# Cutting the mix inputs by tile of tokens and the mix weights by row: a hybrid attention and expert block on one core

## The edit

In the mix stage the attention outputs are no longer cut in eight copies of one 128-row group by all 1,024 tokens, but in sixteen of four groups by one tile of 128 tokens, first the FoX half and then the sliding-window half, whose subtractions stand between the first four evictions. In the last eight products VectorE takes the turned tile ahead of the eviction instead of behind it, and the splits of the next weights move from unit 2 of eight to unit 4. In FoX attention each of the four whole-block splits becomes four rows of 512 columns, the copies behind units 3, 5, 6 and 7 and the subtractions behind units 9, 11, 13 and 15 of every sixteen.

```diff
+        def split_hi_row(act, n, k):
+            if k == 0:
+                act.wait_ge(s_raw[n % RING], raw_done[n])
+                act.wait_ge(s_used, n - RING + 1)
+            w = sub_width(n)
+            ins = act.activation(whi[n % RING][:, k, 0:w], raw[n % RING][:, k, 0:w], ACT.Copy)
+            if k == HK - 1:
+                ins.then_inc(s_hi, 1)
+
+        def split_lo_row(dve, n, k):
+            if k == 0:
+                dve.wait_ge(s_hi, n + 1)
+            w = sub_width(n)
+            ins = dve.tensor_tensor(wlo[n % RING][:, k, 0:w], raw[n % RING][:, k, 0:w],
+                                    whi[n % RING][:, k, 0:w].bitcast(f32), ALU.subtract)
+            if k == HK - 1:
+                ins.then_inc(s_lo, 1)
...
+        HI_UNITS, LO_UNITS = (3, 5, 6, 7), (9, 11, 13, 15)
...
                     for u in range(N_UNITS):
-                        if u % 8 == 2 and u // 8 < RING:
-                            split_hi(act, N_PROJ + u // 8)
...
+                        if u % 16 in HI_UNITS:
+                            split_hi_row(act, N_PROJ + u // 16, HI_UNITS.index(u % 16))
...
                     for u in range(N_UNITS):
-                        if u % 8 == 2 and u // 8 < RING:
-                            split_lo(dve, N_PROJ + u // 8)
                         normalise(u)
...
+                        if u % 16 in LO_UNITS:
+                            split_lo_row(dve, N_PROJ + u // 16, LO_UNITS.index(u % 16))
...
-                    for k in range(KT):
-                        act.activation(T_hi[:, k, :], token_major[:, k, :], ACT.Copy).then_inc(s_T_act, 1)
+                    for ks in (FOX_K, SWA_K):
+                        for t in range(TT):
+                            act.activation(T_hi[:, ks, tile_cols(t)], token_major[:, ks, tile_cols(t)],
+                                           ACT.Copy).then_inc(s_T_act, 1)
...
-                    for k in range(KT):
-                        dve.wait_ge(s_T_act, k + 1)
-                        dve.tensor_tensor(T_lo[:, k, :], token_major[:, k, :], T_hi[:, k, :].bitcast(f32),
-                                          ALU.subtract).then_inc(s_T_dve, 1)
+                    def cut(part, t):
+                        ks = SWA_K if part else FOX_K
+                        dve.wait_ge(s_T_act, part * TT + t + 1)
+                        dve.tensor_tensor(T_lo[:, ks, tile_cols(t)], token_major[:, ks, tile_cols(t)],
+                                          T_hi[:, ks, tile_cols(t)].bitcast(f32), ALU.subtract).then_inc(s_T_dve, 1)
+
+                    for t in range(TT):
+                        cut(0, t)
+                    for u in range(4):
+                        unit(u)
+                        for t in (2 * u, 2 * u + 1):
+                            cut(1, t)
...
-                    for u in range(N_MIX):
-                        if u % TT == 2:
+                    for u in range(4, N_MIX):
+                        if u % TT == 4:
                             for n in splits_after[u // TT]:
                                 split_lo(dve, n)
-                        unit(u)
                         if u >= LAST_MIX + 2:
                             take("mix", u - LAST_MIX - 2)
+                        unit(u)
...
                         if t == 0:
                             pe.wait_ge(s_lo, n0 + 1)
-                            pe.wait_ge(s_T_dve, KT if kind == "swa" else FW // P)
+                        if u < 2 * TT:
+                            pe.wait_ge(s_T_dve, u + 1)
                         unit(u)
```

More of the change, by code:

```diff
@@ L1197, in job @@
                 return 2 * turns.index((kind, t))
+            FOX_K, SWA_K = slice(0, FW // P), slice(FW // P, KT)
+            N_CUT = 2 * TT
             with nc.Block() as block:
@@ L1292, in take @@
                             j = job(kind, t) + g
-                            dve.wait_ge(s_T_act, KT + j + 1)
+                            dve.wait_ge(s_T_act, N_CUT + j + 1)
                             dve.tensor_tensor(T_lo[:, g * 4:g * 4 + 4, tile_cols(t)],
@@ L1304, in unit @@
                         if kind == "fox":
-                            if half == 0 and t == 0:
-                                dve.wait_ge(s_T_dve, KT)
+                            if half == 0:
+                                dve.wait_ge(s_T_dve, TT if t < FW // P else N_CUT)
                             dve.tensor_tensor(dst, mix_bank(u), side[u % SIDE][:, :], ALU.mult).then_inc(s_o3, 1)
@@ L1411, in transposes @@
                             if j >= 2:
-                                pe.wait_ge(s_T_act, KT + j - 1)
-                                pe.wait_ge(s_T_dve, KT + j - 1)
+                                pe.wait_ge(s_T_act, N_CUT + j - 1)
+                                pe.wait_ge(s_T_dve, N_CUT + j - 1)
                             for k in range(4):
@@ L1433, in logits_of @@
                     def logits_of(t):
-                        pe.wait_ge(s_T_dve, KT + job("h2", t) + 2)
+                        pe.wait_ge(s_T_dve, N_CUT + job("h2", t) + 2)
                         if t == 0:
@@ L1466, in _ @@
                         if t < TT:
-                            pe.wait_ge(s_T_dve, KT + job("mix", t) + 2)
+                            pe.wait_ge(s_T_dve, N_CUT + job("mix", t) + 2)
                             if t == 0:
```

## What the kernel has to compute

```python
h = _rmsnorm(hres, norm1_gain[l])
proj = jnp.matmul(h, w_in[l])
fq, fk, fv, flog, sq, sk, sv, ga, gb = jnp.split(proj, cuts, axis=-1)
...
o_a = _fox_attention(_pad_front(fq), _pad_front(fk), _pad_front(fv), _pad_front(log_f))   # 8 heads of 64
o_b = _swa_attention(_pad_front(sq), _pad_front(sk), _pad_front(sv), swa_sinks[l], slopes) # 8 heads of 64
...
mix = jax.nn.sigmoid(ga) * jnp.matmul(o_a, w_fox_out[l]) + jax.nn.sigmoid(gb) * jnp.matmul(o_b, w_swa_out[l])
hres = hres + jnp.matmul(mix, w_out[l])
h2 = _rmsnorm(hres, norm2_gain[l]).reshape(B * L, D_MODEL)
hres = hres + _moe(h2, w_router[l], b_router[l], w_up[l], b_up[l], w_down[l], b_down[l]).reshape(B, L, D_MODEL)
```

## The kernel as it stood

| what | value |
|---|---|
| time, median of 3 runs | 2613.96 us (2605.72 to 2624.93) |
| time of the profiled execution | 2614.18 us, its span 2612.4 us |
| busy: PE / DVE / ACT / POOL | 93% / 65% / 48% / 11% |
| mean granted TensorE clock | 0.964 of full speed |
| granted clock from 840 to 850 us, and from 920 to 970 us | 0.66, and 0.93 |
| one whole-block split: ACT copy, DVE subtraction, 128x2048 | 1.90 us, 2.29 us |
| one DVE eviction of 128x512 in the mix stage; one subtraction of the take | 0.69 us; 0.68 us |

### One profiled run, no edit

The page is one execution under the profiler, slowest core; times in us unless marked ns, Lnnn a source line. Parts: engine busy times, 40 slices in busy tenths (PEclk is TensorE's granted clock), DMA queues, the critical chain, the costliest instruction groups (busy, mean ns, idle before and its releaser), DMA issues.

```text
span 2612.4 us, 44326 instructions
## 1 busy us (share of the span) xinstructions
PE 2437.6 (93%) x15950; PEld 1892.0 (72%) x15951; DVE 1696.0 (65%) x2249; ACT 1266.4 (48%) x1545; POOL 284.7 (11%) x181
## 2 busy tenths in 40 slices
PE   5999999799996979699999999999999999999997
PEld 4877787566665758567777777777777777777775
DVE  5341400045578445768787787789979997788776
ACT  4232311134457023446565565576656665556555
POOL 1000000000000100012112012111102111121211
PEclk9899999879999999799999999999999999999998
DMA  6122211400001423369698797699969997788768
GB/s 203 50 71 88 89 63 49 162 27 18 18 25 62 144 76 118 129 212 357 226 330 294 245 324 270 229 372 369 345 226 380 359 321 242 273 309 315 265 229 284
DMA packets 236709, 533.35 MB, mean 204 GB/s; under 512 B 15259, under 2 KB 33979, under 8 KB 236507
## 3 DMA queue, kind: packets, MB, share of 16 engines
q1 hardware_dynamic: 195472, 455.83, 48.1%
q0 software_dynamic: 18352, 57.95, 8.7%
q10 hardware_dynamic: 22811, 18.58, 2.2%
HBM read 486.74 MB, written 45.57 MB: 204 GB/s over the span
## 4 chain that ended last, share of the span: by engine, by line
PE 35%; DVE 11%; issue 7%; ACT 2%; DMA 2%; DVEq 1%; ACTq 0%; POOL 0%; SPq 0%; POOLq 0%
PE psum L258 8%; PE psum L259 8%; PE psum L260 8%; PE psum L2032 5%; DVE wlo L1895 4%; DVE mlo L1895 2%; PE psum L1986 2%; DMA raw<-w_up_dram 2%; ACT mhi L1742 1%; PE psum L2009 1%; PE psum L2016 1%; DVE up_part L1910 1%; DVE gate_part L1901 1%; DVE gate_part L1906 1%; DVEq L1599 1%
## 5 line engine op out<-in xcount | busy, mean ns | idle before, releaser
L1895 DVE TENSOR_TENSOR wlo<-raw,whi 128x2048 fp32r<-128x2048 f32 x256 | 585.0, 2285 | 116.7 <-ACT whi L1742 114.7
L1742 ACT ACTIVATE whi<-raw 128x2048 fp32r<-128x2048 f32 x256 | 487.4, 1911 | 192.4 <-DMA raw<-w_up_dram 152.0
L1895 DVE TENSOR_TENSOR mlo<-mraw,mhi 128x2048 fp32r<-128x2048 f32 x128 | 292.5, 2285 | 62.0 <-ACT mhi L1742 62.0
L258 PE MATMUL psum<-whi,xT_hi 128*128 128x512 f32 x768 | 311.7, 406 | 0.0
L259 PE MATMUL psum<-wlo,xT_hi 128*128 128x512 f32 x768 | 305.6, 398 | 0.0
L260 PE MATMUL psum<-whi,xT_lo 128*128 128x512 f32 x768 | 305.4, 398 | 0.0
L1742 ACT ACTIVATE mhi<-mraw 128x2048 fp32r<-128x2048 f32 x128 | 241.5, 1913 | 22.4 <-DMA mraw<-w_down_dram 20.7
L258 PE MATMUL psum<-whi,hT_hi 128*128 128x512 f32 (+3 forms) x600 | 235.8, 393 | 1.2 <-PE psum L260 1.2
L259 PE MATMUL psum<-wlo,hT_hi 128*128 128x512 f32 (+3 forms) x600 | 233.7, 389 | 0.0
L260 PE MATMUL psum<-whi,hT_lo 128*128 128x512 f32 (+3 forms) x600 | 231.6, 386 | 0.0
L258 PEld LDWEIGHTS psum<-whi,xT_hi 128*128 128x128 f32 x768 | 145.7, 190 | 38.6 <-issue 8.3
(11 more groups left out here) (280 smaller groups left out, 4720.0 us busy)
## 6 DMA issues: line engine op xcount, KB each, us to landing
raw<-w_up_dram SPq DMA_DIRECT2D x196, 1024.0 KB, 7.4
mraw<-w_up_dram SPq DMA_DIRECT2D x66, 1024.0 KB, 8.4
raw<-w_down_dram SPq DMA_DIRECT2D x64, 1024.0 KB, 7.7
mraw<-w_down_dram SPq DMA_DIRECT2D x64, 1024.0 KB, 6.5
raw<-w_in_dram SPq DMA_DIRECT2D x16, 1024.0 KB, 6.1
gate_d<-stage ACTq DMA_DIRECT2D x32, 256.0 KB
side<-gate_d POOLq DMA_DIRECT2D x32, 256.0 KB, 3.0
xin<-x_dram POOLq DMA_DIRECT2D x8, 512.0 KB, 4.3
```

Source lines behind the costliest of these rows:

```text
L258: pe.matmul(dst, x_hi, w_hi, start=first, stop=False)
L1742: act.activation(mhi[m % MRING][:, :, :], mraw[m % MRING][:, :, :], ACT.Copy).then_inc(m_hi, 1)
L1895: dve.tensor_tensor(mlo[m % MRING][:, :, :], mraw[m % MRING][:, :, :], mhi[m % MRING][:, :, :].bitcast(f32), ALU.subtract).then_inc(m_lo, 1)
```

## Forecast, written ahead of the run

The prediction took the whole kernel as bound by TensorE, which waits where the change acts. It summed 2614 - 4.4 (mix start) - 16 (mix end) - 4 (FoX attention) = 2590 us, range 2577 to 2603.

## On the chip

New time over old: 0.9846, so faster.

The changed kernel takes 2572.78 us (median of 4 runs, 2570.83 to 2575.31) against 2611.23 us before (4 runs, 2605.72 to 2624.93). The ratio is 0.9846, 95% interval 0.9805 to 0.9886: 1.5% faster, and 4 us under the lower end of the predicted range. The runs also lie closer together, 4.5 us from lowest to highest where the kernel before has 19.2.

The account below looks back on a forecast made before the run.

Parts of the forecast that it names:

- The start of the mix stage: Start of the mix stage: cut by tile, the first product starts near 839.8 instead of 844.24 us, gaining about 4.4 us.
- The last eight products: End of the mix stage: VectorE takes rows first, the transposes' 14.7 us of waits close; with some clock regained, about 16 us.
- FoX attention, forecast at 4 us: FoX attention: removing four whole-block splits gains about 7 us, less 3 us for sixteen row pairs; net about 4 us.
- The price of a split: FoX attention: 1.8 us per whole-block split, from half heads of 15.0 us with one and 13.1 us without.
- the charge for the rows: FoX attention: sixteen pairs of short rows mostly fall into waits but add fixed time, 3 us charged for all.
- Nothing behind takes the time back: Stages after the changed ones: they keep the saving, since the expert stage runs on TensorE with weights loaded ahead.

## Review

### Why the size was wrong though the direction was right

The change took 38.9 us out of the profiled span (2612.4 to 2573.5 us), 38.5 us between the medians, and the prediction had 24.4. It also counted down from 2614 us, where the median of all runs of the kernel before is 2611.2. That is 3 us of its miss; the other 14 us are the size of the change. The gain of over 1% that came had chance 0.41 in it, less than the 0.57 for a time within 1%.

The main cause of the outcome is in two places. In FoX attention VectorE no longer waits for ScalarE's copy of a weight block, and with the stalls of TensorE the falls of its clock behind them are gone: 16.8 us. In the last eight products of the mix stage VectorE takes the turned tile first, and TensorE's transposes no longer wait: 17.2 us.

1. The start of the mix stage, forecast at 4.4 us. Right. With the inputs cut by tile of tokens the first product starts 1.5 us behind the first copy instead of 5.9: 4.4 us, and 0.6 us more up to the last eight products. TensorE's clock was low for the first products in both (0.50 from 844 to 848 us before, 0.56 to 0.58 from 824 to 828 us after). No run has this part by itself; the reading is that of the traces.

2. The last eight products, forecast at 16 us. Right. When VectorE takes the turned tile ahead of the eviction, TensorE's transposes wait 1.0 us in all instead of 14.7, and the stretch from the first to the last of these evictions falls from 41.6 to 26.2 us. The last of the six waits lay behind that stretch, which gives 1.8 us more: 17.2 us in all. The waits themselves are 13.7 of them, and the granted clock, 0.93 from 920 to 970 us before and 1.00 after, is some 3.5 (an estimate, 50 us by 0.07). With this one order put back in the changed kernel the stretch was 41.6 us again, the part behind it 122.1 us instead of 120.3, and the kernel took 2591.6 us instead of 2572.8.

3. FoX attention, forecast at 4 us: 7 us for taking away the stalls of four splits, 1.8 us each, less 3 us for sixteen pairs of rows. This is the step that failed; the term measured 16.8 us. The price of a split and the charge for the rows were both off. The split was priced at one half head, the only one whose split was not followed by a fall of the clock. The direct stall there is right, 1.7 us (15.0 us before, 13.3 after), and three splits make about 5 us. But each stall leaves TensorE idle for 1.54 us, and behind two of the three its granted clock stood at 0.50, the lower level of 1.2 GHz, for up to some 17 us (below full speed in the windows from 564 to 584 us): half heads of 20.5, 17.2 and 18.1 us in place of 13.3, 14.8 and 13.1. Less the two direct stalls this is 11 us, the main cause of the miss. What the first split cost cannot be read: the first store came 1.1 us earlier in the changed kernel, but with the same code ahead of it, or with a whole-block copy in the later place, three other profiled kernels had it at 535.3 to 537.5 us instead of 541.9. And the rows cost nothing in the stretch where they stand in waits; only the last half head grew, from 15.3 to 15.9 us.

The runs bear this out. With the rows alone the kernel took 2593.1 us, ratio 0.9922 (0.9898 to 0.9946), and the clock stayed at 1.00 from 528 us to the end of FoX attention. With the mix part alone, and the splits of FoX attention as before, it took 2588.2 us, and the clock fell behind the second, the third and the fourth of these splits. With whole-block splits put back two heads apart in the changed kernel it took 2585.7 us, 13 us over the changed kernel, and its clock fell behind all three splits that began at full clock. Taken together a stall of 1.54 us at full clock was followed by the low clock in eight of nine cases, and the four profiled kernels without it have no low clock between 545 us and the end of FoX attention. The prediction also named no mechanism for the stall, and the change treats it as one of length, since it cuts the block into rows. Length was not it: the copy and the subtraction stood at the same unit, so VectorE waited 1.51 us for ScalarE's copy and then worked 2.29 us, all of it ahead of the row that TensorE needed next. With whole blocks and only the copy moved six units ahead, the kernel took 2568.4 us, as fast as with rows, and a split cost 0.1 us.

4. "Nothing behind takes the time back." Right: the saving was 39.1 us at the last copy before the experts and 38.9 us at the end.

The Trainium skill bears on point 3. Its page "TensorE: Matmul & The Clock Gate", section "What's actually happening", has the throttled level as the default state, which activity releases. The granted clock here agrees: 0.50 at the start of FoX attention (504 to 536 us before), where TensorE had stood idle, and 1.00 later in steady work. The same section says that the number of slow matmuls at a start varies from run to run. The trace agrees for the start: with the same code up to there the granted clock from 528 to 536 us was 1.00 with the rows alone and 0.50 in the changed kernel. Whether a fall behind a stall varies for that reason is not shown.

What stays open: why a low stretch lasted about 17 us in one case and some 7 in another while TensorE was busy throughout, and why the fourth split of the kernel before was followed by none. The idle gap by itself does not decide it. In the sliding-window attention of the kernel before TensorE has a longer one, and its clock was 1.00 in every 4 us from 760 to 800 us:

```profile
773.48 1.09 PE L1069 MATMUL psum<-cst,probs 128*128 128x128 f32 x8 [1.72 <-DVE probs L957]
```

With the rows alone a gap of 1.72 us in the same stage was followed by a clock of 0.50 from 752 to 754 us, without any split near it.

The gains of the two parts taken alone sum to 1.84%, those of the whole change to 1.54%, and the intervals do not tell a real overlap from chance.

### What to carry to other kernels

Where one engine forms the input of another in a borrowed slot of a tight chain, give the first a lead of some units: here the wait is what hurt, and once it was gone the full-length instruction cost 0.1 us. Price a short stall of TensorE by several of its places in the trace and by the granted clock behind each, not by the one with the cleanest neighbour; a kernel whose runs spread widely may owe it to such stalls, though this is a hint and not shown. In a loop where TensorE's next step needs VectorE's work on the previous tile, put that work ahead of the one that must wait for TensorE's current product.

### What was not expected of the hardware

An idle gap of only 1.54 us in FoX attention, with TensorE busy on both sides, was followed by a granted clock of 0.50 in two of three cases in the kernel before, in three of three with the mix part alone, and in all three at full clock in the kernel with spaced splits. A gap of 1.72 us in the next stage was not in the kernel before, and one as long was with the rows alone.

The spread of the run times goes with it in part. With such gaps the runs lay 19.2 us apart in the kernel before, 19.5 with spaced splits and 9.3 with the mix part alone; without them 4.5 us in the changed kernel, 6.3 with the rows alone, 7.8 with the old order in the mix stage and 8.5 with whole blocks in the new places.
